# Moving one key head behind the last norm tile, and two weight subtractions from GpSimd to VectorE

## What was changed

In the first layer's output projection the fourth key head is scaled after the norm of tile 7 and no longer after that of tile 6. In the odd layer the low parts of value chunks 5 and 7 are subtracted by VectorE, in halves of 512 columns, right after it evicts gate tiles 6 and 7; GpSimd only waits for them before it goes on with the next chunk.

```diff
--- before.py
+++ after.py
@@ -390,6 +390,8 @@
         def odd_key_mean(p):
 
             return AX[:, 0, :] if p else PS[:, MKT[1][0] % 2, 1, :]
+
+        LOW_ON_VECTOR = {ODD_C["value", 5], ODD_C["value", 7]}
 
         block = ctx.enter_context(nc.Block())
 
@@ -562,8 +564,12 @@
                     cross(int(c == C0["xq1"]))
                     c += 8
                     continue
+                if c in LOW_ON_VECTOR:
+                    pool.wait_ge(lo_done, c * 2 + 2)
+                    c += 1
+                    continue
                 halved, piece = c in IN_HALVES, 256 if c in FINE else CHUNK_MAX
-                stop = min(x for x in (C0["xq0"], C0["odd"], C0["out_odd"], C0["xq1"], N_CHUNKS) if x > c)
+                stop = min(x for x in (C0["xq0"], C0["odd"], *LOW_ON_VECTOR, C0["out_odd"], C0["xq1"], N_CHUNKS) if x > c)
                 pair, n = COLS[c:c + 2], 0
                 while c + 2 * n + 2 <= stop and COLS[c + 2 * n:c + 2 * n + 2] == pair and all(
                         (c + 2 * n + k in IN_HALVES) == halved and (c + 2 * n + k in FINE) == (c in FINE) for k in range(2)):
@@ -1970,8 +1976,10 @@
                 norm_tile(FEEDS["out_even"], m, m % 2)
                 if m < XHEADS:
                     key_sum(m)
-                if 3 <= m < XHEADS + 3:
+                if 3 <= m < XHEADS + 2:
                     key_head(m - 3)
+                if m == KT - 1:
+                    key_head(XHEADS - 1)
 
             def cross(l):
                 c0, t0, u0 = C0[f"xq{l}"], T0[f"xq{l}"], HN0[f"xq{l}"]
@@ -2214,6 +2222,13 @@
                         return
                     dve.tensor_tensor(HL[:, m, :], RB[:, m, :], HHf[:, m, :], ALU.subtract).then_inc(ryl, 1)
 
+                def weight_low(c):
+                    dve.wait_ge(lo_done, c * 2)
+                    for n in range(2):
+                        w = slice(512 * n, 512 * n + 512)
+                        dve.wait_ge(hi_done, c * 2 + n + 1)
+                        dve.tensor_tensor(WLO[c % 2][:, w], WRAW[c % 2][:, w], WHIf[c % 2][:, w], ALU.subtract).then_inc(lo_done, 1)
+
                 def key_sum(hd):
                     dve.wait_ge(k1_sq, hd + 1)
                     if hd >= 2:
@@ -2248,6 +2263,8 @@
                     else:
                         t = t0 + i
                         evict(ODD_C["gate", m], t, t % 2, RG[:, m, :])
+                        if m >= 6:
+                            weight_low(ODD_C["value", 2 * m - 7])
                         if m == 3:
                             odd_key_heads(0)
                         if m == 0:
```

## The computation

```python
def _mem_kv(mem, g, w_k, k_norm, w_v):
    hm = _rmsnorm(mem, g)
    k = _rmsnorm((hm @ w_k).reshape(bsz, m, X_HEADS, X_HEAD_DIM), k_norm)
    v = (hm @ w_v).reshape(bsz, m, X_HEADS, X_HEAD_DIM)
    return k, v
...
x = x + jnp.concatenate([y_a, y_b], axis=-1) @ p["w_out_even"][e]
...
gate, xr = jnp.split(_rmsnorm(x, p["g_mix"][l]) @ p["w_in_odd"][o], 2, axis=-1)
x = x + (jax.nn.gelu(gate) * y_c) @ p["w_out_odd"][o]
x = x + _mem_attn(_rmsnorm(x, p["g_x"][l]), mem_k[l], mem_v[l], ...)
```

## Baseline

| | |
|---|---|
| time, median of 3 runs | 1565.43 us (1565.31 to 1565.46) |
| profiled execution | 1565.22 us, span 1563.3 us |
| TensorE busy | 1547.8 us (99%) |
| VectorE busy | 985.0 us (63%) |
| ScalarE busy | 643.2 us (41%) |
| GpSimd busy | 669.9 us (43%) |
| chain that ended last, by engine | PE 84%, DVE 6%, issue 4%, ACT 2%, POOL 2% |
| low parts of weights on GpSimd (line 523) | 322 subtractions, 637.7 us |

### One profiled run, no edit

The page is one execution under the profiler, slowest core; times in us unless marked ns, Lnnn a source line. Parts: engine busy times, 40 slices in busy tenths (PEclk is TensorE's granted clock), DMA queues, the critical chain, the costliest instruction groups (busy, mean ns, idle before and its releaser), DMA issues.

```text
span 1563.3 us, 30890 instructions
## 1 busy us (share of the span) xinstructions
PE 1547.8 (99%) x11962; PEld 1488.9 (95%) x11964; DVE 985.0 (63%) x1410; ACT 643.2 (41%) x954; POOL 669.9 (43%) x339
## 2 busy tenths in 40 slices
PE   9999999999999999999999999999999999999999
PEld 7889858998999999999999998999899999999999
DVE  7798885776565564555657879757657552055530
ACT  6332475445433331433335675445543332133321
POOL 3345632461434343434435657554143434343442
PEclk9999999999999999999999999999999999999999
DMA  6343421340322232222323333334122223222222
GB/s 206 130 145 105 129 82 44 106 162 16 120 82 94 86 106 77 81 91 84 107 74 101 107 102 121 109 109 149 39 83 86 90 88 105 68 90 87 92 94 95
DMA packets 43258, 153.91 MB, mean 98 GB/s; under 512 B 5728, under 2 KB 7008, under 8 KB 41896
## 3 DMA queue, kind: packets, MB, share of 16 engines
q1 hardware_dynamic: 43176, 152.75, 29.5%
HBM read 145.53 MB, written 9.30 MB: 99 GB/s over the span
## 4 chain that ended last, share of the span: by engine, by line
PE 84%; DVE 6%; issue 4%; ACT 2%; POOL 2%; DMA 0%; SPq 0%; POOLq 0%; DVEq 0%; ACTq 0%
PE PS L1108 74%; PE AX L1108 3%; POOL WLO L523 2%; DVE TB L2172 1%; DVE SC L1767 1%; ACT PX L864 1%; PE AX L1513 1%; PE AX L1425 1%; PE PS L1403 1%; PE AX L1371 1%; DVE RB L2174 1%; PE AX L1343 1%; PE AX L1344 0%; PE AX L1347 0%; DVE KRC L1823 0%
## 5 line engine op out<-in xcount | busy, mean ns | idle before, releaser
L523 POOL TENSOR_TENSOR WLO<-WRAW,WHI 128x1024 fp32r<-128x1024 f32 (+3 forms) x322 | 637.7, 1992 | 872.1 <-ACT WHI L591 865.3
L591 ACT ACTIVATE WHI<-WRAW 128x1024 fp32r<-128x1024 f32 (+3 forms) x300 | 268.2, 914 | 573.3 <-PE PS L1108 539.3
L1108 PE MATMUL PS<-XH,WHI 128*128 128x272 f32 (+1 forms) x2128 | 443.9, 290 | 4.0 <-DVE XL L1647 1.5
L1108 PE MATMUL PS<-XH,WLO 128*128 128x272 f32 (+1 forms) x2128 | 440.1, 288 | 0.0
L1108 PE MATMUL PS<-XL,WHI 128*128 128x272 f32 (+1 forms) x2128 | 437.7, 287 | 0.0
L1108 PEld LDWEIGHTS PS<-XH,WHI 128*128 128x128 f32 x2128 | 337.2, 188 | 11.5 <-issue 3.7
L1108 PEld LDWEIGHTS PS<-XL,WHI 128*128 128x128 f32 x2128 | 337.2, 188 | 0.0
L1108 PEld LDWEIGHTS PS<-XH,WLO 128*128 128x128 f32 x2128 | 335.3, 188 | 0.0
L1108 PE MATMUL PS<-HH,WHI 128*128 128x272 f32 x1216 | 254.2, 289 | 0.1
L1108 PE MATMUL PS<-HL,WHI 128*128 128x272 f32 x1216 | 252.8, 287 | 0.0
L1108 PE MATMUL PS<-HH,WLO 128*128 128x272 f32 x1216 | 252.8, 287 | 0.0
(11 more groups left out here) (332 smaller groups left out, 1851.4 us busy)
## 6 DMA issues: line engine op xcount, KB each, us to landing
WRAW<-in_w_in_even SPq DMA_DIRECT2D x28, 512.0 KB, 3.3
WRAW<-in_w_up0a SPq DMA_DIRECT2D x22, 512.0 KB, 3.3
WRAW<-in_w_up0b SPq DMA_DIRECT2D x22, 512.0 KB, 3.3
WRAW<-in_w_up1a SPq DMA_DIRECT2D x22, 512.0 KB, 3.3
WRAW<-in_w_up1b SPq DMA_DIRECT2D x22, 512.0 KB, 3.3
WRAW<-in_w_mv SPq DMA_DIRECT2D x16, 512.0 KB, 3.4
WRAW<-in_w_xq SPq DMA_DIRECT2D x16, 512.0 KB, 3.3
WRAW<-in_w_xo SPq DMA_DIRECT2D x16, 512.0 KB, 3.3
```

What stands on the lines that cost most here:

```text
L523: ins = pool.tensor_tensor(WLO[parity][:, w], WRAW[parity][:, w], WHIf[parity][:, w], ALU.subtract)
L591: act.activation(WHI[parity][:, first:last], WRAW[parity][:, first:last], ACT.Copy).then_inc(hi_done, 2 // len(cuts))
L1108: ins = pe.matmul(dst, w, x, start=first, stop=last)
```

## Forecast, written ahead of the run

The prediction took TensorE, busy for 99% of the span, to bound the kernel; 2.7 us lost at the seam less 0.4 us at the value chunks made 2.3 us slower, 1567.7 us, range 1565.2 to 1569.2.

## On the chip

About level: a run takes 0.23% more time than it did.

The changed kernel takes 1568.99 us (median of 12 runs, 1567.74 to 1571.22), the kernel before 1565.38 us (12 runs, 1564.71 to 1566.08). The ratio is 1.0023, with a 95% interval of 1.0016 to 1.0031: 3.6 us slower. The mean granted clock over the span was 0.997 to 0.999 of full speed in the 12 runs of the changed kernel, and 0.999 to 1.000 in the 29 runs of the kernel before that the experiments were timed beside.

What follows compares the result with a forecast made beforehand.

Steps and rivals of the forecast that it cites:

- within 0.2%: Whole kernel: time within 0.2% of the kernel before, chance 0.68, against 0.07 faster and 0.25 slower.
- The wait that goes: Seam before the query projection: last output tile's low part done near 297.6 us, so TensorE's 1.50 us wait goes.
- The wait that comes: Third query chunk: head ends 3.0 us later, chunk ready near 310.8 us, TensorE loses about 2.7 us net.
- Nothing takes it back: After the seam: TensorE has no idle time until about 370 us to take the loss back.
- The value chunks: Odd layer: most of some 2.5 us of waits for GpSimd go, last gated tile limits it; minus 0.4 us.
- The way it could have ended faster: Third query chunk lands early enough all the same: 1.5 us gained there, 1 us at the values, 1563.0 us.

## Review

### Why the prediction was right in direction and mechanism, and low by the clock

**What was forecast and came.** I forecast 1567.7 us, 2.3 us slower, with 1565.2 to 1569.2 us as the range; 1568.99 us lies in it, 3.6 us slower. I gave "within 0.2%" the largest chance, and the measured 0.23% lies just beyond it, on the side that had 0.25.

**The main cause of the measured outcome** is that the fourth key head, moved behind the last tile's norm, starts the load of the third query chunk (a piece of the query projection's weights) 2.6 us later, because that load is issued behind the store of the keys that waits for the head. In the profiled execution TensorE then stood 4.44 us for that chunk and ran its first five microseconds at half the clock. With the key head moved alone the kernel took 1570.20 us against 1565.20 us. With the whole change, but the loads of the third and fourth query chunk issued ahead of that store, it took 1562.63 us against the 1568.99 us of the change as it stands: with the head moved, the load's place behind the store costs 6.4 us.

**The wait that goes.** That TensorE's 1.50 us for the last output tile would go was right: its low part ended at 297.3 us, I had said 297.6 us, and TensorE passed that point without a wait.

**The wait that comes.** I had the head end 3.0 us later, the chunk ready 3.0 us later, and TensorE lose 2.7 us net of the wait it is spared. Counted from ScalarE's rounding of the second query chunk, the head ended 3.1 us and the chunk was ready 3.0 us later; the new wait less the old one, 4.44 - 1.50, is 2.9 us. This step held.

**The clock, which the sum left out.** I took the chunk at 6.0 us, as it ran before. In the profiled execution of the changed kernel it took 8.46 us, because the granted clock stood at 0.50 from 310 to 315 us, after TensorE had stood still since 306 us. In the other eleven runs the mean granted clock over the span was 0.997 to 0.999, so it was below its full level somewhere in them too; where, no trace shows. These 2.45 us are the mis-sized step: with them the seam, the stretch from ScalarE's rounding of the second query chunk to TensorE's end of the third, is 4.44 - 1.50 + 2.45 = 5.4 us slower by its parts, and 5.3 us by the trace. The Trainium skill says in TensorE: Matmul & The Clock Gate, section "What's actually happening", that the engine's clock has just two levels and that an idle engine falls back to the lower one; the trace agrees, with 0.50 behind the 4.44 us of idle time and 1.00 after it had worked on for 5 us. The clock also fell with the key head moved alone (4.33 us of idle time, chunk 7.64 us), and it stayed at 1.00 behind 2.45 us of idle time where the load was put ahead of the store but still behind the head (chunk 6.13 us).

**Nothing takes it back.** I argued that TensorE has no idle time until about 370 us in which a delay could be absorbed. The residual add at 426.40 us of the kernel before came at 430.96 us, 4.6 us later, after a seam that began 0.5 us earlier: about 5.1 of the 5.3 us were still there.

**Why the number still came close.** From the two profiled executions, 3.7 us apart: 5.1 us from the seam, less the 0.5 us by which it began earlier, less 0.9 us at the value chunks. The missed 2.45 us were partly offset by a gain at the values larger than the 0.4 us I forecast, and by the 0.5 us from the start of the kernel, which the change doesn't touch. That the forecast time lay only 1.3 us low is in that part luck.

**The value chunks.** I forecast a gain of 0.4 us: TensorE's waits for GpSimd go, but the last gated tile's low part on VectorE then sets the start of the last eighth of the output projection's first chunk. Both came: TensorE reached the output projection 1.8 us sooner and then stood 0.60 us for that tile, and 0.9 us remained at its first residual add. The 1.01 us that I read as TensorE's wait is idle time of its weight loads, as are the 2.6 us in four waits that the kernel before shows there; the products themselves stood 1.1 us. The two value chunks alone took 1564.65 us against 1565.20 us, ratio 0.9995 (0.9986 to 1.0005), so the size of this gain is not settled beyond "under a microsecond or so" in the time of the kernel. The same run rules VectorE's extra work out as the cause of the loss: the interval's upper end is 0.8 us, against 3.6 us.

**The way it could have ended faster.** I named one: the third chunk lands early enough all the same, 1563.0 us. It doesn't land early by itself, since SyncE issues in order. With the loads moved ahead of the store that condition was made true, and the kernel took 1562.63 us. The Trainium skill says in DMA: Bandwidth & Descriptors, section "Anatomy of one DMA — SWDGE (gpsimd) path", that a transfer waits for semaphores on the engine that issues it and not in the DMA engines; the section is about transfers that GpSimd issues, and this trace agrees for SyncE: the store left at 300.53 us, right behind the head that ended at 300.50 us, and the load only after it, at 301.23 us.

### What to carry to other kernels

Before work is moved later on an engine with time to spare, follow every semaphore it raises: here one of them held a store, and behind the store, in the same in-order queue, stood a load that TensorE needed with 0.3 us to spare. A load that is needed soon should not be issued behind a store that waits for a computation. When a change makes TensorE stand for several microseconds, allow for some of the work that follows to run at half the clock (here another 1.6 and 2.45 us); it hides in busy time and not in any list of waits. And before two traces are compared at a late place, compare when they reached it: here up to 1.35 us of difference was made in the first 50 us, which no edit touched.

### What the runs showed of the hardware that I had not expected

The price of an idle spell is not its length. After 4.44 us of idle time the next 48 products took 8.46 us, after 4.33 us in another kernel 7.64 us, and after 2.45 us 6.13 us, against 6.01 us with no wait. The clock was already at 0.50 when TensorE began again in the first case, and fell about a microsecond after it had begun in the second. Nor does the length alone say whether the clock falls: it stayed at 1.00 behind those 2.45 us, but at the start of the kernel, where TensorE had worked for only 4 to 5 us, it fell behind waits of 1.82, 1.94 and 2.02 us in three executions and stayed at 1.00 behind 1.18, 1.30 and 1.71 us in three others.

VectorE's subtraction for a tile's low part took 0.79 us with GpSimd idle and 1.99 us where GpSimd was subtracting from 294.31 to 296.70 us beside it. It ended 0.59 us behind GpSimd's subtraction; for the tile ahead of it, where VectorE took 2.20 us, it was 0.58 us. Moving the last tile forward put it beside GpSimd's work, and it was still ready in time.
